# Forward scan emitted as one stretch by estimated readiness, norm weights spread by TensorE, c transposed by TensorE

**Trace summary.** One profiled execution on the slowest core, in us unless ns is written; L12 is line 12 of the kernel. 1 busy time (PEld: TensorE's weight loads), 2 busy tenths in 40 slices (PEclk: granted clock), 3 DMA queues, 4 the chain that ended last, 5 costly groups with the idle time before them and its releaser, 6 DMA issues.

```text
span 848.3 us, 16020 instructions; the slowest of 8 cores (830.4 to 848.3 us)
## 1 busy us (share of the span) xinstructions
PE 685.2 (81%) x5128; PEld 420.4 (50%) x5128; DVE 426.5 (50%) x895; ACT 370.7 (44%) x670; POOL 207.1 (24%) x302
## 2 busy tenths in 40 slices
PE   0299868989988687677755788999999999999665
PEld 0146434556544344344433574666666666666532
DVE  2352324433447667746556272556565556555444
ACT  2253434565644736536524352333334444434321
POOL 4410202131200000001011041333333333333243
PEclk9999999999999989999997899999999999999978
DMA  8561756394995893565999983555545454555301
GB/s 203 83 137 32 140 160 123 91 162 105 182 220 171 212 218 113 168 193 133 214 188 168 181 170 92 142 123 140 141 124 139 125 142 129 145 128 138 120 26 74
DMA packets 97633, 120.79 MB, mean 142 GB/s; under 512 B 48320, under 2 KB 66496, under 8 KB 96528
## 3 DMA queue, kind: packets, MB, share of 16 engines
q1 hardware_dynamic: 87280, 106.89, 48.8%
q0 software_dynamic: 10272, 12.89, 12.4%
HBM read 83.18 MB, written 39.08 MB: 144 GB/s over the span
## 4 chain that ended last, share of the span: by engine, by line
PE 57%; DVE 13%; issue 11%; ACT 6%; DMA 5%; POOL 3%; SPq 3%; DVEq 1%; ACTq 0%; POOLq 0%
PE ps_mm L1499 12%; PE ps_mm L1287 10%; PE ps_mm L1456 8%; PE ps_mm L1444 5%; PE ps_mm L1303 5%; DVE sb_cs L1165 3%; PE ps_pd L1408 3%; DMA sb_w_out<-w_out 2%; DVE sb_xn L1034 2%; PE ps_bb L1395 2%; DVE sb_vaf L1108 2%; ACT sb_hn L997 2%; SPq L514 2%; DMA SR_s<-sb_sr 1%; PE ps_bb L1392 1%
## 5 line engine op out<-in xcount | busy, mean ns | idle before, releaser
L1287 PE MATMUL ps_mm<-sb_ut,sb_w_mx 128*128 128x512 bf16 (+1 forms) x512 | 130.4, 405 | 11.5 <-DMA sb_ut<-sb_xn 5.8
L1165 DVE SCALAR_TENSOR_TENSOR sb_cs<-sb_cs,sb_gd,ps_pd 128x514 f32<-128x514 f32 x112 | 83.9, 749 | 31.3 <-PE ps_pd L1408 25.7
L945 ACT ACTIVATE sb_cb<-sb_cs,sb_gd 128x514 bf16<-128x514 f32 x120 | 85.6, 721 | 10.5 <-DVE sb_cs L1165 10.3
L1287 PEld LDWEIGHTS ps_mm<-sb_ut,sb_w_mx 128*128 128x128 bf16 x512 | 51.0, 104 | 73.0 <-issue 28.2
L887 ACT ACTIVATE sb_mxt<-ps_mm 128x512 bf16<-128x512 f32 (+1 forms) x64 | 37.8, 595 | 104.4 <-PE ps_mm L1287 104.3
L1303 PE MATMUL ps_mm<-sb_mxt,sb_cd 128*128 128x512 bf16 x320 | 79.4, 378 | 2.1 <-ACT sb_ctb L901 1.1
L1034 DVE SCALAR_TENSOR_TENSOR sb_xn<-sb_xt,sb_ssr,sb_g_in 128x1024 bf16<-128x1024 f32 x32 | 44.7, 1397 | 60.0 <-POOL sb_ssr L702 59.9
L963 ACT ACTIVATE sb_px<-ps_mm 128x512 bf16<-128x512 f32 x34 | 20.3, 596 | 110.2 <-PE ps_mm L1444 110.2
L803 POOL TENSOR_TENSOR sb_tt<-sb_tt,sb_c 128x1024 f32<-128x1024 f32 x15 | 31.9, 2126 | 144.4 <-DVE sb_tt L1205 144.4
L1499 PE MATMUL ps_mm<-sb_w_out,sb_ypt 128*128 128x512 bf16 x256 | 63.1, 391 | 4.0 <-DMA sb_w_out<-w_out 4.0
L1499 PE MATMUL ps_mm<-sb_w_out,sb_ym 128*128 128x512 bf16 x256 | 61.8, 385 | 1.6 <-POOL sb_ym L811 1.6
(11 more groups left out here) (160 smaller groups left out, 1223.1 us busy)
## 6 DMA issues: line engine op xcount, KB each, us to landing
sb_xt<-xl SPq DMA_DIRECT2D x32, 512.0 KB, 4.7
sb_oo<-xl SPq DMA_DIRECT2D x16, 512.0 KB, 8.3
out<-sb_oo SPq DMA_DIRECT2D x16, 512.0 KB, 3.6
HF_s<-sb_hf SPq DMA_DIRECT2D x14, 512.0 KB, 5.2
sb_hf<-HF_s SPq DMA_DIRECT2D x14, 512.0 KB, 8.5
VAR_s<-sb_var SPq DMA_DIRECT2D x16, 257.0 KB, 3.9
UT_s<-sb_ut SPq DMA_DIRECT2D x8, 512.0 KB, 5.1
C_s<-sb_ctb SPq DMA_DIRECT2D x4, 1024.0 KB, 7.4
```

Of the source, the lines that this page charges most:

```text
L945: e.activation(out=k.CB[T % 2][h][:, :, :], in_=k.CS[h][:, :, :], func=AF.Copy, scale=k.GD[:, T - 16, 4 * d + h:4 * d + h + 1]).then_inc(s ...
L1165: op = e.scalar_tensor_tensor(out=k.CS[h][:, :, :], in0=k.CS[h][:, :, :], scalar=scale, in1=k.PD[:, :, 0:257], op0=ALU.mult, op1=ALU.add)
L1287: op = e.matmul(ps[:, 0:n], lhsT=k.WMX[:, kc, cc * 128:(cc + 1) * 128], rhs=k.UT[b % 2][:, kc, 2:2 + n], start=(kc == 0), stop=(kc == 7))
```

**Timings so far.**

- median of 3 runs (lowest to highest): 850.82 us (847.4 to 875.88)
- the profiled execution, its own time: 849.39 us
- its span on the slowest core (over all cores): 848.3 us (830.4 to 848.3)
- TensorE busy: 685.2 us, 81%
- VectorE, ScalarE, GpSimd busy: 426.5, 370.7, 207.1 us
- packets' time on the hardware queue, share of 16 DMA engines: 48.8%

**Reference program.**

```python
u = rms_norm(x, norm_in_g)                                   # (4, 4096, 1024)
pool_x, pool_z, m_x, m_z = split(u @ w_in, 4)                # four parts of 1024 columns
y_pool = pool_mixer(pool_x) * silu(pool_z)                   # windows 2, 4, 8, 16, one per 256 columns
c = silu(conv5(m_x) + conv_b)                                # centred depthwise convolution
q, k, v = headwise(c, w_q), headwise(c, w_k), headwise(m_x, w_v)   # 4x4 diagonal blocks
log_i, log_f = gates(q, k, v)
h = mlstm(q, k, v, forward) + mlstm(q, k, v, backward)       # 4 heads of 256, chunks of 128, state (256 x 257)
y_m = (head_norm(h) * mh_norm_w + skip_w * c) * silu(m_z)
out = rms_norm(x + concat(y_pool, y_m) @ w_out, norm_out_g)
```

**Patch.** The list from block 5's projection to block 7's scan, with the first bulk elements, is no longer merged block by block: `scan_blocks` puts four queues (scan, fill, gates, tiles) in order by a place along the stretch, and where the next scan step is estimated not to be ready at the running time, it takes a fill step that stands close behind. The transposes of c of blocks 4 to 7 go to TensorE; `CT_s` is gone, and the backward scan gets c transposed by a DMA from the c tile that it loads. 14 and not 16 shares of bulk work are spread over the backward scan, and pair 14's stand in the forward stretch and beside chunks 31 and 30. The norm weights arrive as a column, are put on a diagonal by VectorE and spread over the partitions by a product with ones on TensorE; the identity is loaded first, and the convolution's diagonals are built by channel group (`cd`, 8 of 5) beside block 0's projection. The diff, cut to its core:

```diff
-        out.append((1.0, ([("xstat", 5)] if x == 5 else []) + [("xn", x)] + ([("xdma", x + 3)] if 5 <= x + 3 < 32 else [])))
-        ahead = [("xstat", x + 1)] if x + 1 < 32 and x != 4 else []
+        out.append((1.0, ([("xstat", 5)] if x == 5 else []) + [("xn", x)] + ([("xstat", x + 2)] if x < 3 else []) + ([("xdma", x + 3)] if 5 <= x + 3 < 32 else [])))
+        ahead = [("xstat", x + 1)] if 5 <= x < 31 else []
...
-    return ("U", 0, 28 + i // 4, i % 4)
+    if i < 4:
+        return ("mx", 7, 2 * i)
+    return ("U", 0, 28 + (i - 4) // 4, i % 4)
...
-            out.append((2.0, [("mx", 0, cc), ("mxh", cc)]))
+            out.append((2.0, [("cd", cc), ("mx", 0, cc), ("mxh", cc)]))
...
-    turn = [(0.5, [("cT", T), ("cTa" if T % 2 else "cTd", T)])] if T < 16 else []
+    turn = [(0.5, [("cT", T), ("cTa" if T % 2 else "cTd", T)])]
...
-    out = [(0.6, [("S", 0, T), ("srst", T), ("ctst", T)])] + list(kv) if d == 0 else []
+    out = [(0.6, [("S", 0, T), ("srst", T)])] + list(kv) if d == 0 else []
...
-    out = [(2.0, ([("ct", T) for T in range(4 * b, 4 * b + 4)] if b >= 4 else []) + [("gate", b), ("gb1", b)]), (3.5, [("gexp", b), ("gln", b)])]
+    out = [(2.0, [("gate", b), ("gb1", b)]), (3.5, [("gexp", b), ("gln", b)])]
...
+LENGTH = {"mx": 1.73, "conv": 1.08, "q": 0.25, "gate": 1.6, "gc": 0.7, "vt": 0.22, "cT": 0.45, "S": 0.45, "B": 0.67, "U": 0.25,
+          "px": 1.73, "pz": 1.75, "mz": 1.75, "band": 0.35}
+def needs(st):
+    if st[0] == "mx":
+        b = st[1]
+        return [("xtr", min(4 * b + 4, 31))] + ([("vt", 4 * b - 5, 1), ("gate", b - 2)] if b >= 6 else [])
+    if st[0] == "conv" and st[1] >= 6:
+        return [("S", 0, 4 * st[1] - 5)]
+    if st[0] == "q" and st[1] >= 6:
+        return [("B", 0, 4 * st[1] - 5, 1)]
+    if st[0] == "gate":
+        return [("conv", st[1], 7)]
+    if st[0] == "cT":
+        return [("conv", st[1] // 4, 7)] + ([("U", 0, st[1] - 4, 3)] if st[1] >= 20 else [])
+    if st[0] == "px":
+        return [("conv", 7, 7)]
+    if st[0] == "mz":
+        return [("S", 0, 27)]
+    if st[0] == "band":
+        return [("B", 0, 27, 1)]
+    if st[0] == "S":
+        return [("q", st[2] // 4, 7)]
+    return []
+def scan_blocks():
+    def spread(start, length, elements):
+        total, at, out = sum(w for w, _ in elements), 0.0, []
+        for w, steps in elements:
+            out.append((start + length * at / total, steps))
+            at += w
+        return out
+    scan, gates, fill, tiles = [], [], [], []
+    for i in range(4):
+        b = 4 + i
+        gates += spread(i - 0.25, 0.2, [(1.0, [("gate", b), ("gb1", b)]), (1.0, [("gexp", b), ("gln", b)]),
+                                        (1.0, [("gc", b), ("gz", b)]), (1.0, [("gx", b)])])
+        elements = kv_list(4 * b)
+        for T in range(4 * b, 4 * b + 4):
+            elements += scan_list(0, T, kv_list(T + 1) if T % 4 != 3 else ())
+        scan += spread(i, 1.0, elements)
+        if i < 3:
+            fill += spread(i - 0.2, 1.0, a_list(b + 1))
+        if i < 2:
+            tiles += spread(i - 0.2, 1.0, x_list([x for x in range(4 * b + 9, 4 * b + 13) if x < 32]))
+    fill += spread(2.8, 1.1, [(0.0, [("ldu", 14)])] + bulk_list(15)[:4] + bulk_list(14)[:8] + bulk_list(15)[4:])
+    out, placed, now, pd, bb, state = [], set(("xtr", x) for x in range(25)) | set(("vt", x, 1) for x in range(16)), 0.0, 0.0, 0.0, {}
+    placed |= set(("conv", 4, cc) for cc in range(8)) | set(("q", 4, cc) for cc in range(8))
+    def ready(st):
+        if st[0] == "U":
+            return max(pd, state.get(("vt", st[2]), 0.0))
+        if st[0] == "B":
+            return max(bb, state.get((0, st[2] - 1, 2 * st[3] + 1), 0.0), state.get(("vt", st[2]), 0.0), state.get(("S", st[2]), 0.0))
+        if st[0] == "gc":
+            return state.get(("gate", st[1]), 0.0)
+        if st[0] == "vt":
+            return state.get(("gc", st[1] // 4), 0.0)
+        return 0.0
+    def first(steps):
+        return next((st for st in steps if st[0] in LENGTH), None)
+    def allowed(steps):
+        return all(n in placed for st in steps for n in needs(st))
+    while scan or gates or fill or tiles:
+        heads = sorted((q[0][0], n) for n, q in enumerate((scan, fill, gates, tiles)) if q and allowed(q[0][1]))
+        n = heads[0][1]
+        queue = (scan, fill, gates, tiles)[n]
+        if n in (0, 2) and first(queue[0][1]) and ready(first(queue[0][1])) > now:
+            n = next((m for at, m in heads if m == 1 and at < heads[0][0] + 0.12 or m == 0 and n == 2 and not ready(first(scan[0][1]) or ("none",)) > now), n)
+        steps = (scan, fill, gates, tiles)[n].pop(0)[1]
+        for st in steps:
+            if st[0] in LENGTH:
+                now = max(now, ready(st)) + LENGTH[st[0]]
+            if st[0] == "U":
+                pd = now + 1.7
+                state[st[1:]] = now + 2.8
+            elif st[0] == "B":
+                bb = now + 2.4
+            elif st[0] == "vt" and st[2] == 1:
+                state["vt", st[1]] = now + 2.0
+            elif st[0] == "S":
+                state["S", st[2]] = now + 1.5
+            elif st[0] in ("gate", "gc"):
+                state[st] = now + (5.0 if st[0] == "gate" else 2.0)
+            placed.add(st)
+        out += steps
+    return out
...
-    steps = [("xdma", x) for x in range(5)] + [("cd", 0), ("xstat", 0), ("cd", 1)]
+    steps = [("xdma", x) for x in range(5)] + [("gdiag",), ("xstat", 0), ("grow", 0), ("grow", 1), ("xstat", 1)]
     for x in range(5):
-        steps += [s for _, e in x_list([x]) for s in e] + {0: [("cd", 2)], 1: [("cd", 3)], 2: [("wld", "mx"), ("cd", 4)]}.get(x, [])
-    for b in range(8):
+        steps += [s for _, e in x_list([x]) for s in e] + {2: [("wld", "mx")]}.get(x, [])
+    for b in range(5):
         steps += merged(a_list(b), b_list(b - 1) if b > 0 else [], x_list([x for x in range(4 * b + 5, 4 * b + 9) if x < 32]),
                         fold_lists(b))
-        if b == 7:
-            steps += [("ldu", 14)]
     bulk = []
-    for p in range(14, 6, -1):
+    for p in range(13, 6, -1):
         bulk += bulk_list(p)
-    share = sum(w for w, _ in bulk) / 16
-    steps += merged(b_list(7), bulk_list(15))
-    steps = paced(steps, (("px", 8), ("pz", 8), ("mz", 8), ("out", len(WO_ROWS)))) + [("wld", "wo2")]
+    steps += scan_blocks()
+    share = sum(w for w, _ in bulk) / 14
+    steps = paced(steps, (("px", 8), ("pz", 8), ("mz", 8), ("out", len(WO_ROWS))))
...
+        if T >= 17:
+            steps += [("ldct", T - 1)]
         part, w = [], 0.0
-        while bulk and (w + bulk[0][0] / 2 <= share * 1.001 or T == 16):
+        if T >= 30:
+            part = bulk_list(14)[8:14] if T == 31 else bulk_list(14)[14:]
+        while T < 30 and bulk and (w + bulk[0][0] / 2 <= share * 1.001 or T == 16):
...
+    e.dma_start(out=k.IDF[:], in_=k.ident[:, :]).then_inc(s["c_idf"], 16)
+    e.dma_start(out=k.SM[:], in_=k.small[:, :]).then_inc(s["c_sm"], 16)
...
-                e.dma_start(out=k.SM[:], in_=k.small[:, :]).then_inc(s["c_sm"], 16)
-                e.dma_start(out=k.G_IN[:], in_=k.bcast[:, 0:D]).then_inc(s["c_gin"], 16)
-            elif x == 4:
+            if x == 4:
...
-        elif kind == "ct":
-            T = a[0]
-            sp.after("act", "conv", T // 4, 7)
-            ct_free(sp, T)
-            e.dma_start_transpose(out=k.CT[T % 4][:].rearrange("p (c q) -> p c q", q=128),
-                                  in_=k.CTB[(T // 4) % 2][:, T % 4, :, :].rearrange("p c q -> p (c q)")).then_inc(s[f"ct{T % 4}"], 16)
-        elif kind == "ctst":
-            T = a[0]
-            sp.wait_ge(f"ct{T % 4}", 16 * (T // 4 - 3))
-            e.dma_start(out=k.CT_s[T - 16, :, :], in_=k.CT[T % 4][:]).then_inc(s[f"ctst{T % 4}"], 16)
...
+        elif kind == "ldct":
+            T = a[0]
             sp.after("pe", "vt", 31, 1)
             sp.after("dve", "xn", 31)
-            sp.wait_ge(f"ctst{T % 4}", 16 * (T // 4 - 3))
-            e.dma_start(out=k.CT3[T % 2][:], in_=k.CT_s[T - 16, :, :]).then_inc(s[f"ldqv{T % 2}"], 16)
-            sp.wait_ge("srst", 16 * (T - 15))
-            e.dma_start(out=k.ST[T % 2][:, :, :], in_=k.SR_s[T - 16, :, :].rearrange("p (h t) -> p h t", t=128)).then_inc(s[f"ldqv{T % 2}"], 16)
+            if T <= 29:
+                sp.after("pe", "U", 1, T + 2, 3)
+            sp.wait_ge(f"ldc{T % 3}", 16 * (ldx_nth(T) - (1 if T % 3 == 1 else 0)))
+            e.dma_start_transpose(out=k.CT3[T % 2][:].rearrange("p (c q) -> p c q", q=128),
+                                  in_=k.C3[T % 3][:, :, :].rearrange("p c q -> p (c q)")).then_inc(s[f"ldqv{T % 2}"], 16)
...
-            pool.wait_ge("c_idb", 16)
+            pool.wait_ge("dve_idb", 1)
             pool.wait_ge("c_sm", 16)
-            e.tensor_tensor(out=k.CD[:, j * 8:(j + 1) * 8, :], in0=k.IDB[:, :].unsqueeze(1).broadcast_to([128, 8, 128]),
```

(78 more changed lines are left out.)

**Predicted.** Different limits by stage: waits for normalised tiles at the start, state-update and eviction waits in the forward scan, TensorE in the backward scan. Savings of 6, 7 and 11 us made 24 us, giving 826 us, range 800 to 850 us.

**After the run.** Run time went down by 0.95%.

The changed kernel takes 842.01 us (median of 13 runs, 839.13 to 846.2) where the kernel before took 851.29 us in the same session: ratio 0.9905, 95% interval 0.988 to 0.993. It is faster by about 1%, 8 to 9 us, where 24 us were forecast. In the profiled executions the slowest core went from 848.3 to 839.5 us, and the cores moved closer together: from 830.4 to 848.3 us before, from 833.2 to 839.5 us after. Each ratio compares a kernel with the kernel before in the same session and leaves out the executions that fell into the chip's slower state, while the medians hold all executions.

A forecast was written before the change was run, and what follows sets the result against it.

The forecast's parts named there:

- three terms of the sum: Whole kernel: start 6 us less, forward scan 7 us less, backward scan 11 us less; together 24 us.
- The start: First 40 us: norm weights off the DMA queue, GpSimd diagonals no longer ahead of first statistics; 6 us of 35 saved.
- The forward scan: From 240 to 500 us: TensorE has 213 us of work, idle time falls from 66 to about 40 us; 7 us less.
- both additions: Forward scan, on TensorE: sixteen transposes of c, 8 us, and eight bulk elements drawn forward, 11 us.
- The backward scan: From 520 to 800 us: TensorE is the limit, 265.6 of 280 us busy; 11 us less work gives 11 us less.
- The way to slower: Backward scan: c's DMA transposes late behind c's load, 3 us in 15 chunks, 45 us, about 870 us; slower by over 2%: 0.12.

**Why the forecast of 24 us less became 9.**

The direction was right, the size was not: 842 us lies between 800 and 850, but faster by over 2% had been given 0.63, and it is 1%. That the time lies in the range is owed to the range's width, for none of the three terms of the sum came out.

The main cause of the measured gain is the new order of the forward scan. Put alone into the kernel before it gives 844.3 us, ratio 0.9908 (0.9872 to 0.9945), where the whole change gives 0.9905 (0.988 to 0.993). It shortens the forward scan from 216.0 to 206.8 us (mean of the cores), because other work stands where TensorE waited for the state update on VectorE (37.2 us of waits before, 18.9 with the order alone on the same core, 11.7 after the whole change). That kernel also asks for the DMA transposes of c later, which was not tried by itself. Everything else in the change nets to nothing that the time of the slowest core shows; by the mean span of the cores in the profiled executions it costs 4 us (841.0 before, 831.5 with the order alone, 835.7 after the whole change).

The main cause of what was missing is one wait at the start, which the new start made longer: without it the changed kernel takes 831.5 us.

*The start, forecast at 6 us.* The first projection does come 10.8 us earlier, more than forecast. But where the forward scan begins only 2.9 us of that are left (257.0 us, and 259.9 with the old start in the changed kernel), and with the old start the changed kernel takes 844.4 us, ratio 0.9945 (0.9902 to 0.9988), not clearly more. The step that failed: a lead at the first projection was taken as time saved at the end, without a look at what the next stage waits for. There TensorE multiplies the gate weights with 24 block-diagonal tiles that VectorE builds (the fold), and the kernel makes it wait for all 32, a wait that was 1.15 us behind the old, later start and is 3.5 us now. The granted clock falls behind it, and the same work takes 9.4 us where it took 4.9 us without the wait. With the fold waiting only for the 24 tiles that it reads, and nothing else altered, the changed kernel takes 831.5 us, ratio 0.9795 (0.9752 to 0.9837), and the forward scan begins 8.5 us earlier. This wait is the largest single thing that was missing from the sum. How much the same edit would give with the old start was not run.

*The forward scan, forecast at 7 us less with 19 us of added work and idle time cut from 66 to 40 us.* It became 3.3 us less (212.7), and from 240 to 500 us TensorE is still idle for 58.5 us. The step that failed is that idle time on TensorE would hold both additions. Each alone fits: with the transposes and without the bulk the forward scan takes 204.2 us, with the bulk and without the transposes 204.8 us, with neither (and the old start) 206.8 us. With both it takes 212.7 us. Leaving the transposes to the DMA gives 834.5 us in all, ratio 0.9827 (0.977 to 0.9884). And room for one of them is made by the order: in the merged order of before, the transposes alone lengthen the forward scan to 226.1 us and the kernel to 868.7 us, 2.3% over before. What the two together run into was not isolated. The trace of the changed kernel shows products waiting for VectorE to empty their shared banks (5.4 us before the fill's convolution, 4.6 us before the scan's v products), and 12.6 us of waits for the eviction on ScalarE.

*The backward scan, forecast at 11 us less.* It became 2.3 us less. Eight bulk elements, 11 us by their weights, do leave it, and put back they cost 5.9 us (333.4 for 327.5), but drawn forward they cost the forward scan 8.5 us: 841.4 us without the draw and 842.0 with it can't be told apart. The step that failed is that the backward scan is limited by TensorE from its first chunk. All of the drawn work came out of its first two chunks, and there TensorE waits: in the changed kernel 3.5 us for a DMA transpose of c, 2.1 us for the normalised head outputs. The sum also put the DMA transposes at nothing: with the same bulk in it, this scan takes 333.4 us with them and 327.7 us with c's transpose loaded from HBM, 5.7 us more. The trace of one core shows 3.9 us of that as a single wait and most of the rest as the lower clock behind it.

*The way to slower, operands 3 us late in every chunk of the backward scan and 870 us*, did not come about. The DMA transpose of c is waited for once, 3.5 us, at the scan's second chunk; from 520 us on no DMA stands in the list of TensorE's waits:

```profile
PE ps_pd L1519 <- DVE sb_cs L1271: 12.1, 13, 1.2
PE ps_bb L1503 <- DVE sb_hf L1282: 8.0, 2, 7.7
PE ps_mm L1598 <- ACT sb_hn L1097: 7.3, 8, 3.2
```

**What to carry to other kernels.**

A stage that starts earlier saves time only as far as the next wait that doesn't move with it; follow a lead through the trace stage by stage, against the same kernel without it, and look at each in-order wait for operands that the instruction doesn't read. Idle time made of many short waits in one in-order queue is not free room: measure what an addition costs alone and together with the others, because here each of two additions fitted and both did not. When work is drawn from a limited stage into another, time both stages.

**What the runs showed of the hardware.**

VectorE and GpSimd slowed each other just ahead of the wait at which the start's lead was lost. The normalisation of a 128x1024 tile, with two inputs in on-chip memory, took 1.27 us while GpSimd was idle and 2.20 to 2.27 us beside GpSimd's 128x640 products. In the pair at 35 us the product, which began 0.12 us earlier, took 1.25 us and the normalisation 2.21 us:

```profile
35.26 1.25 POOL L805 TENSOR_TENSOR sb_cd<-sb_idb,sb_sm 128x640 bf16<-128x640 bf16 x1
```

```profile
35.38 2.21 DVE L1134 SCALAR_TENSOR_TENSOR sb_xn<-sb_xt,sb_ssr,sb_g_in 128x1024 bf16<-128x1024 f32 x1 [8.93 <-POOL sb_ssr L799]
```

At 50.31 us GpSimd starts two such products, which take 3.45 us together, and at 50.44 us VectorE starts the normalisation. 1.25 us of the first product and then 1.27 us would end at 52.83 us; it ends at 52.64 us. That fits one waiting for the other to finish, and not the two sharing. The Trainium skill, page "SBUF — State Buffer", section "Who interferes with whom", says that a VectorE instruction with two inputs in SBUF contends with a GpSimd instruction that reads SBUF, and that the port pair which the two engines share is an exclusive lock; the trace agrees, with those numbers.

TensorE's granted clock fell during an idle time of 3.5 us: from 60 to 69 us it was 0.50, the 1.2 GHz of its two levels and not 2.4 GHz, and the five products at 61.20 us took 2.29 us where they took 1.24 us without the wait. TensorE worked without a break through that stretch, and at 69.33 us a fold product took 0.37 us again where it had taken 0.58 us. The Trainium skill, page "TensorE: Matmul & The Clock Gate", section "What's actually happening", calls the low clock the default, from which activity releases the engine; the fall and the later rise in this trace agree with it.
